# A new closing stage, an f32 first gather and reordered routing in a hybrid decoder step

## The chip, the cores and the metric

The kernel runs on one core of a Trainium2 chip. The metric is the device time of one execution in microseconds. The core has five engines with a queue each: TensorE (PE in the rows), VectorE (DVE), ScalarE (ACT), GpSimd (POOL) and SyncE (SP), which here only issues transfers. They are coupled by semaphores alone. TensorE writes to eight banks of an accumulation memory (`bank[0]` to `bank[7]`), from which VectorE and ScalarE read.

## The reference, cut to what matters

One decoder layer runs over 288 tokens of width 1024: 256 prompt tokens and 32 sample tokens. After an attention sub-layer and a memory sub-layer comes the mixture of experts, and a last layer norm:

```
tok    = concat(xp, xs)                           # 288 x 1024, f32
logits = tok @ w_router + b_router                # 32 experts
top_val, top_e = top_k(logits, 4); gates = softmax(top_val)
for each expert e, in blocks of its tokens:
    gate, up = split(x_e @ w_gu[e] + b_gu[e])     # 1024 -> 2 x 1024
    act = (min(up, clipped) + 1) * gate * sigmoid(1.702 * gate)
    y_e = act @ w_down[e] + b_down[e]             # 1024 -> 1024
ffn = sum over the four experts of gate * y_e
out = layer_norm(alpha * tok + ffn) * ln3_g + ln3_b
```

The weights of one expert are 12 MB, of all 32 some 400 MB. They are read once.

## The kernel before

**Stages.** The attention and memory sub-layers fill the first 405 us. They end in a layer norm whose result `x2T` holds the tokens turned: features in partitions, tokens in columns. Then comes the routing, then a loop over blocks of at most 32 tokens of one expert (51 blocks in this run), then the closing stage.

**Routing.** The norm's last part is spread over the engines: VectorE multiplies pairs of feature blocks by the inverse root (`scale_pair`), ScalarE applies scale and shift block by block (`layer_norm`, L1683) and signals `norm_done`. In its middle, after four blocks, ScalarE runs `router_exps`. TensorE makes the logits (L984 ahead of the root, then L988 and L990), waits for the mask of the four best experts from VectorE (`mask16`, L2266), and makes the ranks of the tokens within their experts (L998 to L1002). VectorE turns the ranks into block counts (L2272 to L2286) and signals `route_ready`. After the ranks, `turn_tokens` turns `x2T` back in six half tiles, in `TOKEN_ORDER`: tile 0, 1 and the samples, first halves first. ScalarE copies each to bf16 (`token_first`), VectorE takes the remainder (L2234), ScalarE rounds that too (`token_second`), and VectorE and GpSimd take the third part (L454, L455). So `tokn` and `toks` hold the tokens as three bf16 parts that sum to f32. ScalarE also keeps them times alpha in f32, `acc` and `acc2` (`token_scaled`, signal `token_acc`). TensorE waits for all of this ahead of `gather(0)` (L1062, L1064), which picks the first expert's tokens by products with a 0/1 matrix from GpSimd (`pick`). Then it turns the gates' selection (`turn_sel`, L1071). ScalarE copies the gathered tokens (`gathered`), GpSimd makes the bias operand (L1394), and the first block starts (L1090, L1095).

VectorE makes the gates after its third parts (L2295 to L2305), and after them sorts the 30 experts other than the first two by their block counts into `order`, on 900 elements of one partition (L2313 to L2344), and signals `order_ready`.

**The weights stream.** SyncE issues the chunks of 1 MB, twelve for an expert, into a ring of 18 slots (12 in `ring`, 6 in `area`). Chunks 10 and 11 wait for `x2_used`, which TensorE signals after the turns, because they overwrite `x2T`. Chunks 16 and 17 wait for `order_ready`. Every later chunk waits until TensorE has used its slot in the last block of the expert before (`slot_free`). Experts with many blocks are seated between those with few.

**A block.** TensorE multiplies the gathered tokens by the first weights (L1095), adds the outputs of the block before to the totals by products (L1034, L1037), gathers for the next block (L1062), turns the activations (L1107) and multiplies by the second weights (L1118). VectorE and ScalarE work between.

**The closing stage.** `combine_last` adds the last block's outputs. VectorE adds them to `acc` (L2391), takes the statistics of tile 0 and tile 1 (L2398, L2400), copies the samples from four groups of partitions to one (L2421) and takes theirs. ScalarE makes each root as exp(-0.5 ln(x)) (L1843, L1845) and normalises (L1852); GpSimd and VectorE multiply by `ln3_g` and add `ln3_b` (L1423 to L1429, L2431, L2433), and three stores write the result.

Of the kernel before, what the change touches and what calls it, by code (L numbers as in the profile page):

```python
# [31 lines left out]
P = 128  # L32
# [120 lines left out]
def build(nc, A, O):  # L153
    ctx = ExitStack()
    with ctx:
# [77 lines left out]
        acc = carve(area, 4608, 3, D)  # L233
# [8 lines left out]
        token_rest = [area[:, at:at + 512] for at in (8704, 9216, 9728, 10240, 10752, 8192)]  # L242
# [25 lines left out]
        key, val = area[0:1, 16224:16224 + REST], area[0:1, 16256:16256 + REST]  # L268
        place = area[0:1, 16288:16288 + REST]
        cmp_s = carve(area, 13760, REST, REST)[0:1]  # L270
        who_s = carve(area, 10240, REST, REST)[0:1]
# [12 lines left out]
        ln3 = carve(ring, 6 * SLOT, 2, D)  # L284
# [59 lines left out]
        router_go = sem("router_go")  # L344
        token_high = sem("token_high")
        token_mid = sem("token_mid")
        tokens_ready = sem("tokens_ready")
# [22 lines left out]
        added = sem("added")  # L370
        fin_var = sem("fin_var")
# [32 lines left out]
        POOL_THIRDS, DVE_THIRDS = (0, 2, 1), (4, 3, 5)  # L404
# [106 lines left out]
        def _(pe):  # L511
# [458 lines left out]
            def turn_tokens(c, h):  # L970
                a, r = CHUNKS[c]
                if c < 2:
                    last, full = turn_blocks(("tok", c, h), [x2T[:, b, a:a + r] for b in range(4 * h, 4 * h + 4)])
                else:

                    ps, full = open_fill(("tok", c, h))
                    for q in range(4):
                        b = 4 * h + q
                        for j in range(REPS):
                            last = pe.matmul(ps[r * j:r * j + r, P * q:P * q + P], x2T[:, b, a:a + r], C("ident"), start=True, stop=True)  # L980
                last.then_inc(full, 1)

            ps, full = open_fill(("lg",))
# [8 lines left out]

            pe.wait_ge(zeroed, 11)
# [11 lines left out]
            for n, i in enumerate(TOKEN_ORDER):  # L1005
                c, h = divmod(i, 2)
                pe.wait_ge(norm_done, KB + 4 * h + 4)
                if n >= 4:
                    pe.wait_ge(token_acc, n - 3)
                turn_tokens(c, h)  # L1010
            pe.wait_ge(*last_fill())
            pe.sem_inc(x2_used, 1)
            pe.sem_inc(picked, 1)

            for c in range(3):
                for h in range(2):
                    await_read(pe, ("tok", c, h))
            pe.wait_ge(token_acc, 6)
            for name in (("lg",), ("rank",)):
# [1446 lines left out]
```

## Time and profile before

| | |
|---|---|
| Median of 3 executions | 1421.66 us (1419.51 to 1423.37) |
| Profiled execution | 1420.86 us |
| Its span, first to last instruction | 1419.1 us |
| Mean granted TensorE clock | 0.936 of 2.4 GHz |
| Busy: TensorE products, its loads, VectorE, ScalarE, GpSimd | 86%, 48%, 30%, 22%, 18% |
| Moved by transfers | 481.73 MB, 339 GB/s mean |

The span is what the rows are in: microseconds from the first instruction. Busy shares are means over stages with different limits, so the rows are read by stage. In a timeline row the first number is the start, the second the time from there to the end of the last instruction in the row, `x8` the number of instructions, and the bracket the idle time ahead and what ended it.

### The profile page before, as it was taken

To read this page: it belongs to the slowest core of one execution; us is meant where nothing else is said; L and a number is where in the kernel's file an instruction comes from. 1 tells how busy PE (TensorE), PEld (TensorE's weight loads), DVE (VectorE), ACT (ScalarE), POOL (GpSimd) and SP (SyncE) were. 2 spreads that over 40 slices of the span, in tenths; PEclk is the share of its full clock that TensorE was granted. 3 is DMA by queue.
4 is the path that set the end of the run, shared out by engine and by line. 5 is a ranking of instruction groups with operands and counts; after the bars stand their busy time and mean duration, and the time that the engine had idled before them with its cause. 6 is when DMAs were issued, how large, how long until landed. Compare 5 with 4: busy or idle time off the path is not lost.

```text
span 1419.1 us, 33850 instructions
## 1 busy us (share of the span) xinstructions
PE 1217.5 (86%) x13196; PEld 680.5 (48%) x13197; DVE 423.2 (30%) x920; ACT 307.2 (22%) x619; POOL 249.2 (18%) x541
## 2 busy tenths in 40 slices
PE   8999999988877989898987979878797887978873
PEld 6787767776553535344542524334342342424321
DVE  3336632333445322222321312212221221312215
ACT  0035433222143212111211112111120111211114
POOL 2000010000113312222221212122131221212112
PEclk9999999999988999999998989899898998989886
DMA  9426695335974998989899999999999999999994
GB/s 309 134 79 241 209 320 188 119 119 208 353 294 190 415 416 340 419 345 419 361 419 418 416 418 418 418 419 416 416 419 418 418 418 416 417 419 418 419 417 164
DMA packets 117500, 481.73 MB, mean 339 GB/s; under 512 B 8042, under 2 KB 40978, under 8 KB 84466
## 3 DMA queue, kind: packets, MB, share of 16 engines
q1 hardware_dynamic: 115682, 475.50, 84.4%
q0 software_dynamic: 1728, 5.53, 1.1%
q8 instruction: 28, 0.46, 0.1%
q10 hardware_dynamic: 48, 0.13, 0.0%
q14 instruction: 14, 0.11, 0.0%
HBM read 475.49 MB, written 5.64 MB: 339 GB/s over the span
## 4 chain that ended last, share of the span: by engine, by line
PE 45%; DMA 26%; SPq 15%; DVE 7%; issue 4%; ACT 3%; DVEq 0%; ACTq 0%
DMA ring<-in_w_down 14%; PE bank L1095 13%; PE bank L539 13%; SPq L1190 10%; DMA area<-in_w_down 6%; PE bank L1118 6%; SPq L1188 4%; PE bank L529 3%; PE bank L548 3%; DVE area L2360 2%; DMA ring<-in_w_gu 2%; DMA area<-in_w_gu 2%; ACT area L1448 1%; PE bank L893 1%; DMA ring<-in_cache_mem_v 1%
## 5 line engine op out<-in xcount | busy, mean ns | idle before, releaser
L1095 PE MATMUL bank<-ring,area 128*32 128x512 f32 x2192 | 286.1, 653 | 62.9 <-DMA ring<-in_w_gu 62.9
L2371 DVE TENSOR_SCALAR area<-bank 128x256 f32<-128x256 f32 x51 | 21.7, 425 | 716.2 <-PE bank L1095 716.2
L1448 ACT ACTIVATE area<-bank 128x256 f32<-128x256 f32 (+5 forms) x303 | 125.1, 446 | 449.4 <-PE bank L1118 200.5
L1095 PEld LDWEIGHTS bank<-ring,area 128*32 128x32 f32 x2192 | 70.3, 114 | 247.2 <-DMA ring<-in_w_gu 139.2
L1095 PE MATMUL bank<-area 128*32 128x512 f32 x1072 | 140.1, 647 | 34.2 <-DMA area<-in_w_gu 34.2
L539 PE MATMUL bank<-ring 128*128 128x288 f32 x640 | 158.3, 410 | 3.0 <-DMA ring<-in_w_in 1.3
L1118 PE MATMUL bank<-ring,area 128*32 128x256 f32 x2240 | 132.9, 381 | 22.9 <-DMA ring<-in_w_down 15.9
L2360 DVE TENSOR_TENSOR area<-area,bank 128x512 f32<-128x512 f32 (+1 forms) x255 | 143.8, 627 | 5.5 <-PE bank L1034 5.5
L539 PEld LDWEIGHTS bank<-ring 128*128 128x128 f32 x640 | 122.4, 192 | 37.5 <-DVE ring L1876 1.4
L1402 POOL TENSOR_SCALAR area<-consts,area 128x128 f32<-128x128 f32 x156 | 123.1, 799 | 11.1 <-POOL area L1398 11.1
L1823 ACT ACTIVATE area<-area 128x256 f32<-128x256 f32 x51 | 21.3, 417 | 469.6 <-DVE area L2371 469.6
L1394 POOL COPY area<-area 96x32 bf16 x52 | 11.5, 222 | 624.1 <-PE bank L1064 624.1
L1118 PEld LDWEIGHTS bank<-ring,area 128*32 128x32 f32 x2240 | 78.6, 109 | 68.6 <-DMA ring<-in_w_down 26.9
L1095 PEld LDWEIGHTS bank<-area 128*32 128x32 f32 x1072 | 34.7, 113 | 125.6 <-DMA area<-in_w_gu 75.0
L1062 PEld LDWEIGHTS bank<-area 128*128 128x128 bf16 x2496 | 75.2, 96 | 25.4 <-issue 17.6
L1062 PE MATMUL bank<-area 128*128 128x32 bf16 x2496 | 80.3, 177 | 7.6 <-ACT area L1448 7.6
L1064 PE MATMUL bank<-area 96*128 96x32 bf16 x416 | 73.0, 177 | 0.0
L1118 PE MATMUL bank<-area 128*32 128x256 f32 x1024 | 60.4, 381 | 8.2 <-DMA area<-in_w_down 4.9
L1823 ACT ACT_TABLE_LOAD x51 | 65.4, 1283 | 1.4 <-issue 0.5
L1034 PE MATMUL bank<-area 32*128 32x256 f32 x832 | 63.5, 422 | 0.6 <-ACT area L1448 0.6
L1390 POOL TENSOR_SCALAR area<-consts,area 128x32 bf16<-128x32 f32 x156 | 54.7, 367 | 11.2 <-POOL area L1385 11.2
L1034 PEld LDWEIGHTS bank<-area 32*128 32x128 f32 x832 | 40.2, 198 | 22.7 <-issue 20.8
(235 smaller groups left out, 1089.2 us busy)
## 6 DMA issues: line engine op xcount, KB each, us to landing
ring<-in_w_gu SPq DMA_DIRECT2D x170, 1024.0 KB, 19.2
ring<-in_w_down SPq DMA_DIRECT2D x88, 1024.0 KB, 22.5
area<-in_w_gu SPq DMA_DIRECT2D x86, 1024.0 KB, 19.6
area<-in_w_down SPq DMA_DIRECT2D x40, 1024.0 KB, 22.6
ring<-in_w_in SPq DMA_DIRECT2D x12, 1024.0 KB, 9.8
ring<-in_w_mkv SPq DMA_DIRECT2D x8, 1024.0 KB, 7.9
ring<-in_cache_k SPq DMA_DIRECT2D x16, 512.0 KB, 6.9
ring<-in_cache_v SPq DMA_DIRECT2D x16, 512.0 KB, 5.5
```

Of the source, the lines that this page charges most:

```text
L539: last = pe.matmul(ps[:, 0:n], w[:, k, col:col + P], src[:, k, 0:n], start=(k == 0), stop=(k == KB - 1))
L1034: return pe.matmul(bank[at][:, col:col + 256], selT[rows, P * c:P * c + P], y_s[rows, :], start=True, stop=True)
L1062: pe.matmul(bank[0][:, CAP * m:CAP * m + CAP], tokn[:, part, c, P * m:P * m + P], pick[:, c, :], start=(c == 0 and part == 0), stop=False)
L1064: last = pe.matmul(bank[0][:, CAP * m:CAP * m + CAP], toks[0:96, P * m:P * m + P], pick[0:96, 2, :], start=False, stop=True)
L1095: last = pe.matmul(bank[1][CAP * j:CAP * j + CAP, :], xgT[:, k, :], quarter(w, j), start=False, stop=(k == KB - 1))
L1118: last = pe.matmul(bank[2][CAP * j:CAP * j + CAP, 0:256], actT[:, r, CAP * i:CAP * i + CAP], w[:, r, 256 * j:256 * j + 256], start=(f == 0 ...
L1188: sp.dma_start(dst, gu_src(e, j)).then_inc(s, 16)
L1190: sp.dma_start(dst.rearrange("p (r n) -> p r n", r=2), dn_src(e, j - KB)).then_inc(s, 16)
L1402: pool.tensor_scalar(gpick[:, c, :], C("diag4" if c == 2 else "slot4"), rcol[:, c:c + 1], gcol[:, c:c + 1], ALU.is_equal, ALU.mult).then_i ...
L1448: return act.activation(out, in_, ACT.Copy, scale=scale)
L1823: act.activation(sig_s, gate_s, ACT.Sigmoid, scale=SW_ALPHA).then_inc(sig_ready, 1)
L2360: dve.tensor_tensor(a, a, ps, ALU.add).then_inc(added, 1)
```

## The change

The diff has three parts.

*Routing.* The first three half tiles are turned ahead of the ranks, and their scaled copies are put into the middle of the norm on ScalarE. The turned tiles have banks of their own (`TOKEN_BANK`). TensorE gets products whose results are not read (`idle_products`), 16 ahead of the logits, 4 and 6 around the products that seat the experts. The sorting runs in 32 partitions and ends in two small products on TensorE (`order_full`). It stands ahead of the gates. The remainders and third parts stand behind the order, all on VectorE.

*First gather.* It multiplies the f32 `acc` and `acc2` by a f32 0/1 matrix instead of the three parts, and ScalarE divides by alpha in its copy. GpSimd's `ebias` waits for the bias products of the block before (`bias_used`), not for the gather.

*Closing stage.* The samples stay in their four groups of partitions; their mean and square are averaged over the groups by one product with `group_mean`. Roots are a reciprocal on VectorE and a square root on ScalarE, with one table. Normalising and scaling of tile 1 and the samples are two instructions on VectorE each. SyncE loads the scale and shift a second time for the samples' layout, in eight transfers. Stores are split in seven.

```diff
+            idle_products(16, 7)
             ps, full = open_fill(("lg",))
...
+            await_read(pe, ("lg",))
+            await_read(pe, ("sq", 1))
+            pe.wait_ge(norm_done, KB + 4)
+            for i in TOKEN_ORDER[:3]:
+                turn_tokens(i)
             pe.wait_ge(zeroed, 11)
             pe.wait_ge(route_ready, 1)
...
+            pe.wait_ge(norm_done, 2 * KB)
+            await_read(pe, ("rank",))
+            for i in TOKEN_ORDER[3:]:
+                turn_tokens(i)
+            idle_products(4, 0)
+            pe.wait_ge(seated, 1)
+            pe.matmul(bank[1][0:1, 0:REST], expert_id, seat_s, start=True, stop=True)
+            pe.matmul(bank[1][0:1, NE:NE + REST], own_count, seat_s, start=True, stop=True).then_inc(order_full, 1)
+            idle_products(6, 0)
+            pe.wait_ge(token_full, 6)
             pe.sem_inc(x2_used, 1)
             pe.sem_inc(picked, 1)
+            pe.sem_inc(bias_used, 1)
...
+            def idle_products(count, at):
+                for i in range(count):
+                    pe.matmul(bank[at][:, 0:P], C("ident"), C("one"), start=True, stop=True)
...
+            def gather_first():
+                pe.wait_ge(first_picked, 1)
+                pe.wait_ge(token_acc, 6)
+                for m in range(KB):
+                    for c in range(2):
+                        pe.matmul(bank[0][:, CAP * m:CAP * m + CAP], acc[:, c, P * m:P * m + P], first_pick[:, c, :],
+                                  start=(c == 0), stop=False)
+                    last = pe.matmul(bank[0][:, CAP * m:CAP * m + CAP], acc2[:, P * (m % 2):P * (m % 2) + P], first_pick_s[:, m // 2, :],
+                                     start=False, stop=True)
+                last.then_inc(picked, 1)
             pe.wait_ge(gates_ready, 1)
+            pe.wait_ge(token_read, 1)
             turn_sel().then_inc(sel_turned, 1)
+            gather_first()
+            pe.wait_ge(order_read, 1)
...
-            layer_norm(1, "y2", x2T, 24, 32, nothing, router_exps)
+            def first_half_in():
+                router_exps()
+                for i in TOKEN_ORDER[:3]:
+                    token_scaled(i)
+            layer_norm(1, "y2", x2T, 24, 32, nothing, first_half_in)
+            token_first(TOKEN_ORDER[0])
+            for i in TOKEN_ORDER[3:]:
+                token_scaled(i)
+            for i in TOKEN_ORDER[1:]:
+                token_first(i)
...
             act.wait_ge(sel_turned, 1)
             copy(selT, bank[3][:, 0:3 * P]).then_inc(selT_ready, 1)
+            gathered(0, 1.0 / ALPHA)
+            for i in TOKEN_ORDER:
+                token_second(i)
+            act.sem_inc(acc_ready, 1)
...
-                pool.wait_ge(picked, n + 2)
+                pool.wait_ge(bias_used, n + 1)
                 pool.tensor_copy(ebias[0:96, :], ...)
...
+            for i, name in enumerate(("ln3_g", "ln3_b")):
+                for j in range(REPS):
+                    sp.dma_start(ln3_s[NS * j:NS * j + NS, i, :],
+                                 A[name][:, 256 * j:256 * j + 256].broadcast_to([NS, 256])).then_inc(ln3_in, 16)
...
-            pool.wait_ge(ln3_in, 32)
+            pool.wait_ge(ln3_in, 16 * (2 + 2 * REPS))
             pool.wait_ge(fin_norm, 1)
+            pool.tensor_tensor(acc[:, 0, 0:512], acc[:, 0, 0:512], ln3[:, 0, 0:512], ALU.mult).then_inc(fin_pool, 1)
```

VectorE in the closing stage, in its new order (`step` and `settle` let each instruction finish ahead of one that reads it):

```diff
+            dve.tensor_tensor(acc2, acc2, bank[2][:, 256:512], ALU.add).then_inc(added, 1)
+            step(dve.bn_stats(up_s[:, 0:6], acc2))
+            step(dve.bn_aggr(moments(2), up_s[:, 0:6]))
+            dve.scalar_tensor_tensor(square, mean, mean, square, ALU.mult, ALU.add).then_inc(fin_part, 1)
             final_add(0)
             final_stats(0)
+            final_inverse(0)
+            dve.wait_ge(fin_sum, 1)
             final_add(1)
+            dve.wait_ge(fin_root, 1)
+            dve.scalar_tensor_tensor(small[:, 28:29], moments(0)[:, 0:1], -1.0, small[:, 24:25], ALU.mult, ALU.mult).then_inc(fin_scale, 1)
+            step(copy(moments(2), bank[3][:, 256:258]))
+            step(dve.scalar_tensor_tensor(square, mean, mean, square, ALU.mult, ALU.subtract))
+            step(dve.tensor_scalar(square, square, 0.0, -1.0, ALU.min, ALU.mult))
+            final_inverse(2)
             final_stats(1)
+            final_inverse(1)
+            dve.wait_ge(ln3_in, 16 * (2 + 2 * REPS))
+            final_apply(2, 2, acc2, ln3_s[:, 0, :], ln3_s[:, 1, :])
+            final_apply(1, 3, acc[:, 1, :], ln3[:, 0, :], ln3[:, 1, :])
+            dve.wait_ge(fin_norm, 2)
+            x = acc[:, 0, 512:D]
+            step(dve.tensor_tensor(x, x, ln3[:, 0, 512:D], ALU.mult))
+            dve.tensor_tensor(x, x, ln3[:, 1, 512:D], ALU.add).then_inc(fin_ready, 1)
```

Here `final_inverse` is an addition and a reciprocal of one column, and `final_apply` is two `scalar_tensor_tensor` over the tile, the second behind ScalarE's square root. On ScalarE `preload_act_table_set("sqrt_and_others")` stands behind the last block.

The new sorting on VectorE, behind the block counts:

```diff
+            step(dve.tensor_tensor(first_pick, ..., ALU.is_equal))
+            dve.tensor_scalar(first_pick_s.rearrange("p j n -> p (j n)"), C("diag4"), rankm[:, 2, 0:1], None,
+                              ALU.is_equal).then_inc(first_picked, 1)
+            step(dve.scalar_tensor_tensor(key, counts, 64.0, key_base, ALU.mult, ALU.add))
+            step(dve.tensor_tensor(count_s, C("ident", 0, NE, NE), nxf[0:NE, :], ALU.mult))
+            step(dve.tensor_tensor(own_s, C("ident", FIRST, NE, NE), key, ALU.mult))
+            step(dve.tensor_reduce(own_count, count_s, AX, ALU.add))
+            step(dve.tensor_reduce(own_key, own_s, AX, ALU.add))
+            step(dve.tensor_scalar(cmp_s, key, own_key, None, ALU.is_gt))
+            step(dve.tensor_reduce(place, cmp_s, AX, ALU.add))
+            dve.tensor_scalar(seat_s, C("seat", 0, REST, NE), place, None, ALU.is_equal).then_inc(seated, 1)
+            token_remainder(TOKEN_ORDER[0])
```

## Rows read from the trace of the kernel before

**Rows 1.** The page's forty slices, DMA: busy tenths, one digit for a slice of 35.5 us.

```profile
DMA  9426695335974998989899999999999999999994
```

**Rows 2.** Stretches (us): length, busy us of each engine (instructions), PEclk, DMA share, GB/s.

```profile
548.00:552.00 4.00, 4.00 (x60) 2.17 (x56) 0.00 (x0) 1.67 (x2) 1.50 (x4) 1.00 0.01 2
```

**Rows 3.** Timeline of TensorE, 413 to 437: start, length, line, operation, operands, count, [idle before].

```profile
413.16 1.06 PE L988 MATMUL bank<-consts,area 128*128 128x32 f32 x4 [4.48 <-DVE area L2224]
...
418.55 1.97 PE L529 MATMUL bank<-consts,ring 128*128 128x128 f32 x8
...
420.44 1.60 PE L980 MATMUL bank<-consts,ring 128*32 128x128 f32 x32
...
421.98 0.66 PE L529 MATMUL bank<-consts,ring 128*128 128x128 f32 x4
...
433.55 0.32 PE L1062 MATMUL bank<-area 128*128 128x32 bf16 x6 [7.65 <-ACT area L1448]
...
435.04 0.88 PE L1071 MATMUL bank<-consts,area 128*128 128x128 f32 x3
...
436.81 7.94 PE L1095 MATMUL bank<-ring,area 128*32 128x512 f32 x64
```

**Rows 4.** Timeline of VectorE, 419 to 444.

```profile
419.04 0.25 DVE L2272 SCALAR_TENSOR_TENSOR area<-bank,area 128x96 f32<-128x96 f32 x1
...
420.69 0.14 DVE L2286 CAST area<-area 1x1 int32<-1x1 f32 x1
...
432.15 0.17 DVE L2295 RECIPROCAL small<-small 128x3 f32<-128x3 f32 x1
...
434.30 0.28 DVE L2305 SCALAR_TENSOR_TENSOR area<-consts,area 128x128 f32<-128x128 f32 x1
...
443.80 0.17 DVE L2344 CAST area<-area 1x32 int32<-1x32 f32 x1
```

**Rows 5.** Timeline of ScalarE, 413 to 436.

```profile
413.80 2.18 ACT L1683 ACTIVATE ring<-ring,vec 128x288 f32<-128x288 f32 x4 [1.35 <-DVE ring L2127]
...
431.35 1.39 ACT L1448 ACTIVATE area<-bank 128x512 f32<-128x512 f32 x3
...
435.24 0.38 ACT L1448 ACTIVATE area<-bank 128x256 f32<-128x256 f32 x1 [2.50 <-PE bank L1064]
```

**Rows 6.** Timeline of GpSimd, 430 to 437.

```profile
430.13 0.39 POOL L1385 TENSOR_TENSOR area<-area,consts 128x3 f32 x1 [0.41 <-issue]
...
435.38 0.93 POOL L1394 COPY area<-area 96x32 bf16 x1 [2.78 <-PE bank L1064]
```

**Rows 7.** Half-microsecond stretches; PEclk is the granted clock, 1.00 is 2.4 GHz.

```profile
411.00:411.50 0.50, 0.00 (x0) 0.00 (x0) 0.50 (x1) 0.50 (x1) 0.49 (x1) 0.82 0.99 410
...
421.50:422.00 0.50, 0.50 (x21) 0.29 (x9) 0.50 (x2) 0.14 (x1) 0.00 (x0) 0.94 0.91 377
...
438.50:439.00 0.50, 0.50 (x8) 0.17 (x4) 0.50 (x1) 0.00 (x0) 0.50 (x1) 0.87 0.00 0
```

**Rows 8.** The tail, 1396 to 1419: timelines of VectorE, GpSimd, SyncE; issues, KB, us to landing.

```profile
1396.12 1.42 DVE L2391 TENSOR_TENSOR area<-area,bank 128x256 f32<-128x256 f32 x4 [5.51 <-PE bank L1034]
...
1397.56 1.29 DVE L2398 BATCH_NORM_STATS2 area<-area 128x6 f32<-128x512 f32 x2
...
1402.91 5.18 DVE L2421 COPY area<-area 32x256 f32<-32x256 f32 x4
...
1415.41 1.21 DVE L2433 TENSOR_TENSOR area<-area,ring 32x1024 f32<-32x1024 f32 x1
...
1402.56 2.34 POOL L1423 TENSOR_TENSOR area<-area,ring 128x1024 f32<-128x1024 f32 x1 [9.46 <-ACT area L1852]
...
1380.44 1.20 SPq L1244 DMA_DIRECT2D ring<-in_ln_b  x1
...
ring<-in_ln_b SPq DMA_DIRECT2D x1, 512.0 KB, 15.7
...
out_y_prompt<-area SPq DMA_DIRECT2D x2, 512.0 KB, 2.6
```

More of the change, by code:

```diff
@@ L968, in _, with turn_tokens @@
             norm_sums(1)
-            def turn_tokens(c, h):
+            def turn_tokens(i):
+                c, h = divmod(i, 2)
                 a, r = CHUNKS[c]
[L972 to L978, printed above, removed]
+                ps = bank[TOKEN_BANK[i]]
+                for q in range(4):
+                    b = 4 * h + q
+                    if c < 2:
+                        last = pe.transpose(ps[:, P * q:P * q + P], x2T[:, b, a:a + r], C("ident"))
+                    else:
                         for j in range(REPS):
                             last = pe.matmul(ps[r * j:r * j + r, P * q:P * q + P], x2T[:, b, a:a + r], C("ident"), start=True, stop=True)
-                last.then_inc(full, 1)
+                last.then_inc(token_full, 1)
+            def idle_products(count, at):
+                for i in range(count):
+                    pe.matmul(bank[at][:, 0:P], C("ident"), C("one"), start=True, stop=True)
+            idle_products(16, 7)
             ps, full = open_fill(("lg",))
@@ L1089, in expert_block @@
                 for j in range(REPS):
-                    pe.matmul(bank[1][CAP * j:CAP * j + CAP, :], ebias[0:96, :], quarter(bgu, j), start=True, stop=False)
+                    last = pe.matmul(bank[1][CAP * j:CAP * j + CAP, :], ebias[0:96, :], quarter(bgu, j), start=True, stop=False)
+                last.then_inc(bias_used, 1)
                 pe.wait_ge(xg_ready, n + 1)
@@ L2222, in _ @@
             dve.wait_ge(stored, 16 * 2)
+            step(dve.tensor_reduce(expert_id, C("tri", rows=NE), AX, ALU.add))
+            step(dve.tensor_scalar(key_base, C("iota", FIRST, NE, NE), -1.0, 64.0, ALU.mult, ALU.add))
+            settle()
+            step(dve.tensor_scalar(expert_id, expert_id, -1.0, P - 1.0, ALU.mult, ALU.add))
             ps = await_fill(dve, ("lg part",))
@@ L2385, in _, with moments @@
             n = dve.snap(blocks_done)
+            def moments(c):
+                return small[:, 16 + 2 * c:18 + 2 * c]
             def final_add(c):
                 for j in range(REPS):
[L2389 removed]
+                    dve.wait_ge(comb, n * 5 + 1 + REPS * c + j + 1)
                     a = acc[:, c, 256 * j:256 * j + 256]
[L2391 removed]
+                    step(dve.tensor_tensor(a, a, bank[LAST_BANK[c][j]][:, 0:256], ALU.add))
@@ new lines, in final_apply @@
+            def final_apply(c, i, x, gamma, beta):
+                settle()
+                step(dve.scalar_tensor_tensor(x, x, moments(c)[:, 0:1], gamma, ALU.subtract, ALU.mult))
+                settle()
+                dve.wait_ge(fin_root, i)
+                dve.scalar_tensor_tensor(x, x, small[:, 24 + c:25 + c], beta, ALU.mult, ALU.add).then_inc(fin_ready, 1)
+            dve.wait_ge(added, n * 5 + 1)
+            dve.wait_ge(comb, n * 5 + 1)
+            dve.tensor_tensor(acc2, acc2, bank[2][:, 256:512], ALU.add).then_inc(added, 1)
@@ L2413, in _ @@
             final_add(1)
-            final_scale(0)
-            dve.wait_ge(added, n * 5 + 9)
-            final_stats(1)
-            dve.wait_ge(comb, n * 5 + 9)
-            dve.tensor_tensor(acc2, acc2, bank[LAST_BANK[0][0]][:, 256:512], ALU.add).then_inc(added, 1)
-            dve.wait_ge(added, n * 5 + 10)
-            for j in range(REPS):
-                step(copy(acc[0:NS, 2, 256 * j:256 * j + 256], acc2[NS * j:NS * j + NS, :]))
-            final_scale(1)
-            settle()
-            final_stats(2)
```

251 lines of the change are left out of this document (100 added, 151 removed).

## The prediction

> **What bounds the kernel now.** I read the page's forty slices first, then the share of the DMA engines by stretch, and last the order of time around the two places that the diff touches. The slices show the weights stream at nine tenths and more in most slices from the fourteenth to the last but one [rows 1]. A stage bound by its transfers gains nothing from faster arithmetic, so the question is when the stream can start and what comes after it. It is not free at its head: the next two chunks wait for the order of the experts, which VectorE ends at 443.97 [rows 4], and later the transfers all but stop at 548 to 552 [rows 2]. There SyncE waits until TensorE releases a slot, by taking the first chunk in an expert's last block. The stream hangs on the start of the first block, and each later release follows at a fixed distance. So I take every microsecond by which the second block starts earlier as one off the end. The reader is to see there that a stage can be bound by transfers and still move whole with the compute that starts it.
>
> Ahead of the first block TensorE mostly waits: 4.48 us for the logits, 7.65 us for the thirds of the token tiles, and the first block's products start at 436.81 [rows 3]. Behind the stream is a serial tail: the first add of it is at 1396.12 and the last step ends at 1416.62 [rows 8], of a span of 1419.1.
>
> **Clock.** The granted clock goes from 2.4 to 1.2 GHz at 411.3, within TensorE's pause that began at 408.7, and comes back at 421.6, after ranks and turns without a hole from before 418.55 on; it is low again at the start of the first block and back at 438.6 [rows 7]. The low level doubles a turned tile: eight 128x128 take 1.89 us start to start before the next kind begins, or 0.236 each, where four at the high level take 0.66 with their latency, about 0.11 each [rows 3]. The first block's 64 products take 7.94 us [rows 3], and 1.8 us of it, 436.8 to 438.6, lie at the low level [rows 7]: warm they are 0.9 shorter, 7.0.
>
> **The change, ahead of the first block.** An f32 product is issued as two instructions (the 4 of L988 are the two of its loop), a turn as one.
> - 16 idle products are 32 instructions of 0.11, 3.5 us, from 408.7 to 412.2. The logits come at 413.16, so the pause hides them. If they ran at 0.236 they would take 7.6 and hold up the logits by 3.1. I take 3.5, as the clock was high when the pause began. The logits' products (1.06 and 0.34 cold) then save 0.6.
> - The first three half tiles are turned once four norm blocks are done: ScalarE's four end at 415.98 [rows 5]. Warm they take 0.5+0.5+1.0 = 2.1 us (cold 1.89+1.60 = 3.5 [rows 3]), so they end at 418.1. Today's ranks end as the first turn starts, 418.55 [rows 3], and could now end at 417.95; behind the turns they end at 418.7, and VectorE takes them at 418.75 against 419.04 [rows 4]. Its part up to the count is 1.8 us (419.04 to 420.83 [rows 4]): 420.55. Cold it is 422.0.
> - ScalarE puts three scaled copies ahead of its last four norm blocks. Queued behind them are those norm blocks, and behind these the second half of the turns. The copies wait for the turned tiles and end at 418.9; four blocks of 2.18 in all [rows 5] end at 421.1. Then 2.1 us of turns to 423.2, and the second three copies end by 424.0.
> - VectorE: pick masks and the new order in 32 partitions, some ten small operations. The old ones on 900 elements of one partition are gone. At about 0.2 each (the smallest rows of [rows 4] are 0.14 to 0.25) they end at 422.5. One remainder, 0.7, then the gates, 432.15 to 434.58 or 2.5 us [rows 4]: ready at 425.75. The old order ended at 443.97 [rows 4]; the new one ends near 427, so the next two chunks go out 17 us earlier. It costs nothing, as they are not wanted before expert 1.
> - TensorE: 8 idle instructions, the seats, 12 more, 2.6 us behind the turns at 423.2: 425.9, just at the gates. Cold they are 5, and then they are the path. SyncE's release and GpSimd's first selection are queued behind them. GpSimd takes 6.2 us from its first subtraction (430.13) to the end of the expert's bias (436.31), of which 2.8 are a wait for the gather [rows 6]; without it 3.4, so it is ready at 429.4, hidden by the gather with 2.5 to spare. The weight chunks behind that release come about when they do now.
> - Turning the gates' selection: 0.88 cold [rows 3], taken 0.5: 426.4.
> - **The f32 gather.** 24 products, 48 instructions with a full 128x128 load each, against 56 in bf16, of which six take 0.32 with their latency and the next kind starts 0.16 behind the first. No row has the f32 kind warm. Bounds: 0.03 each as in the bf16 gather, 1.4 us, and 0.265 as L988 cold, 12.7 us [rows 3]. The nearest row in load and clock is the warm turn, 0.11: 5.3 us. It ends at 431.9. Moving 32 columns instead of 128 can only help if the load doesn't set the pace.
> - ScalarE's copy of 0.38 [rows 5]: the first block starts at 432.4 instead of 436.81, 4.4 earlier, and 0.9 shorter: 5.3.
>
> The thirds of the tiles move behind the order. ScalarE's six second parts come after its gather copy: eight copies of some 0.55 (a copy of 512 and two of 256 columns take 1.39 [rows 5]), 432.4 to 436.9, and the last third part ends 0.7 later, 437.6. The first block's products end at 439.4, so they cover this by 1.8 us; were that cover gone, each late microsecond would be lost. Today these parts stand ahead of the gather: the last token copies run from 431.35 [rows 5].
>
> The Trainium skill ("TensorE: Matmul & The Clock Gate", Part 4: PE-mode transpose) says that turns don't count as busy for the clock. By that, turning tiles ahead of the ranks would not hold it, and the gather would be paid cold at 0.236: 11.3 instead of 5.3. The row of 421.6 [rows 7] bears against it: the clock rose after ranks, turns and small products, with 1.9 us of turns among them.
>
> **The change, behind the stream.** Today three roots, each behind loads of tables, follow one another, and four copies between partitions take VectorE from 1402.91 to 1408.09: 5.18 us, where four adds of as many columns take 1.42. GpSimd's multiply of 2.34 us lies beside them [rows 8], and I read the copies as held by it. Roots, loads and copies go. The new chain on VectorE, which is never long without work:
> sample add 0.4 from 1396.0; its statistics 0.9 (1397.3); four adds 1.4 (1398.7, by the four of 1.42); statistics 1.3 and 0.2, inverse 0.4 (1400.7); four adds 1.4 and the bias of the scale (1402.3); samples' inverse, five small ones, 1.0 (1403.3); statistics and inverse of tile 1, 1.9 (1405.3); samples' two of 0.43 (1406.2); tile 1, two of 1.24 (1408.8, priced as the 1024 columns of L2433 at 1.21); half of tile 0, 1.4 (1410.3). Then a store of 256 KB: 2.3 us, taken a little under the 2.6 of 512 KB [rows 8], and 0.5 of end: 1413.1. The extra loads of the last scale and shift are eight of 32 KB, behind the one issued at 1380.44 that lands 15.7 us later, at 1396.1 [rows 8]; they are wanted at 1403. At the stream's rate they are 0.6 us. I add 0.6 for one of the small scalings being caught behind GpSimd (bounds 0 and 2.3, two halves of its 2.34): 1413.7. Gain 5.4, with bounds 3.5 and 6.5.
>
> **Sum.** 5.3 + 5.4 = 10.7 off the profiled execution's 1420.86 (span 1419.1 and 1.8 around it) gives 1410.2. The median is 0.8 above that execution: 1411.0.
>
> **Rivals.**
> - *The clock falls in the routing all the same* (0.22). TensorE still has holes of 2.1 us at 413.9 and of 2.4 at 418.7, and the fall of 411.3 came 2.6 after the last product. If it falls there, the turns, the idle products (5 for 2.6) or part of the gather are cold: 2 to 6 us back, 3.5 in the middle. 1414.5, and with the whole gather cold 1417.
> - *The stream does not follow* (0.08). The shares near one speak for it, the gaps against it. Then only the tail's gain is left: 1416.3.
> - *A cheap gather* (0.10): with 0.05 an instruction 2.9 us less there, of which GpSimd's readiness at 429.4 leaves some 2.6: 1408.4, and with nothing caught in the tail 1407.8.
> - *The small loads bound the tail* (0.03), the other side. If the eight loads don't pipeline but land one after another, all of them hold GpSimd's multiply and VectorE's scaling. From the last landing 7.8 us remain (as above from 1405.3 to 1413.1), and the stream's end is 5.3 earlier, so the span is 1396.1 + 8t + 7.8 - 5.3 = 1398.6 + 8t: beyond the 1419.1 of now if t is over 2.6 us. For: a store of 512 KB by itself takes 2.6 [rows 8]. Against: the stream's loads overlap (a full share of the engines), and these have a thirty-second of a chunk's bytes. At t = 3.3 the span is 1425.0, the time 1427.6.
> - *Both gains mostly gone* (0.05): first half cold and tail caught twice: 1418.5.
>
> The forecast has the rest, 0.52.
>
> **Range.** Below, the cheap gather, no catch, and half a microsecond more in the tail: 1407. Above, the cold routing and the stream that does not follow: 1416.5. What a measurement can tell from no change is 0.3%, 4.3 us, so same is 1417.4 to 1425.9: 0.05 from the last rival and some of the cold ones, 0.06 in all. Slower 0.03; faster 0.91.
>
> **What would show it.** After: granted clock high from 405 to 440 (else the first rival); logits' products at 413.2 and the ranks near 418; 48 gather instructions spread over some 5 us just before the first block's products; those at 432.4 and in 6.9 us; SyncE's wait for the order gone or a few us; the gap that is now at 548 to 552 about 5 us earlier; no copies of several us in the tail, and its last scaling at 1405.0 if the stream's end moves as the second block does. A first block that starts no earlier, or a gap that stays, makes the prediction wrong.

## The result

The changed kernel takes 1416.71 us in the median of 12 executions, the kernel before 1421.51 in 12 beside them. The ratio is 0.9965 (95% interval 0.9958 to 0.9972), 4.8 us faster. The forecast was 1411.0 and the range 1407.0 to 1416.5. The sign is right; the size is less than half, and the time lies above the range.

The profiled execution of after has a span of 1414.9 us, against 1419.1. The gain is nearly all at the end, and the routing lost 2.4 us. Below, "warm" is a granted clock of 2.4 GHz and "cold" one of 1.2. The profiles differ by up to 3.7 us in when they reach the routing, so I measure from a common mark, the start of the norm's last sums. Here it is in both kernels, in the kernel before with the second block's first products, up to which I measure; start, length, line, operation, operands and count, as in [rows 3]:

```profile
407.08 1.40 PE L796 MATMUL bank<-partial,consts 128*128 128x288 f32 x4
...
452.42 7.08 PE L1095 MATMUL bank<-ring,area 128*32 128x512 f32 x64
```

TensorE in the kernel after, from that mark to the second block:

```profile
407.23 1.40 PE L807 MATMUL bank<-partial,consts 128*128 128x288 f32 x4
408.47 3.73 PE L998 MATMUL bank<-consts 128*128 128x128 f32 x32
...
413.78 0.63 PE L1006 MATMUL bank<-consts,area 128*128 128x32 f32 x4 [1.38 <-DVE area L2244]
...
416.75 1.94 PE L988 MATMUL bank<-consts,ring 128*128 128x128 f32 x8 [2.14 <-ACT ring L1710]
418.62 1.94 PE L992 MATMUL bank<-consts,ring 128*32 128x128 f32 x32
420.49 0.26 PE L1021 MATMUL bank<-area 128*128 128x32 bf16 x3
...
423.65 1.97 PE L988 MATMUL bank<-consts,ring 128*128 128x128 f32 x8 [2.40 <-ACT ring L1710]
425.55 1.94 PE L992 MATMUL bank<-consts,ring 128*32 128x128 f32 x32
...
430.93 0.49 PE L1094 MATMUL bank<-consts,area 128*128 128x128 f32 x3
431.25 0.53 PE L1103 MATMUL bank<-area 128*128 128x32 f32 x4
...
435.86 1.00 PE L1103 MATMUL bank<-area 128*128 128x32 f32 x4
...
437.22 0.62 PE L1126 MATMUL bank<-area 96*32 96x512 bf16 x4
437.76 9.52 PE L1132 MATMUL bank<-ring,area 128*32 128x512 f32 x64
...
454.95 7.08 PE L1132 MATMUL bank<-ring,area 128*32 128x512 f32 x64
```

Set beside [rows 3]: the 16 idle products fill the pause ahead of the logits as forecast (3.73 us for 32 instructions). Behind them little is as forecast. The first eight turns take 1.87 us to the next kind, the low clock's price, and stand ahead of the ranks, which start at 420.49; in the kernel before, the ranks were done at 418.55. The second turns (423.65, 425.55) are cold too. The gather's first four instructions take 0.53 us and its last group of four 1.00. The first block's products start at 437.76 and take 9.52, against 436.81 and 7.94.

The granted clock says why. Half-microsecond stretches of after, columns as in [rows 7]:

```profile
415.00:415.50 0.50, 0.00 (x0) 0.00 (x0) 0.47 (x5) 0.50 (x3) 0.00 (x0) 0.94 1.07 442
...
429.00:429.50 0.50, 0.50 (x8) 0.32 (x6) 0.00 (x0) 0.50 (x2) 0.00 (x0) 0.91 0.00 0
...
435.50:436.00 0.50, 0.50 (x6) 0.50 (x6) 0.00 (x0) 0.00 (x0) 0.00 (x0) 0.92 1.02 418
...
442.50:443.00 0.50, 0.50 (x8) 0.12 (x4) 0.46 (x1) 0.48 (x2) 0.00 (x0) 0.76 0.04 16
```

A value between 0.50 and 1.00 is a stretch in which it changes. It falls to 1.2 GHz near 415.4, comes back near 429.1, falls again near 435.9 and is back near 442.7. The third row is the one to look at: TensorE and its weight loads are busy for all of the half microsecond in which the clock falls. It had been busy with the f32 gather since 431.25.

VectorE in after, where the logits wait, and where it takes the ranks:

```profile
412.82 0.27 DVE L2239 TENSOR_REDUCE area<-consts 32x1 f32<-32x128 f32 x1 [1.11 <-ACT area L1688]
...
413.29 0.43 DVE L2244 TENSOR_TENSOR area<-bank,area 128x288 f32<-128x288 f32 x1
...
421.29 0.26 DVE L2290 SCALAR_TENSOR_TENSOR area<-bank,area 128x96 f32<-128x96 f32 x1 [1.73 <-PE bank L1025]
```

Three small operations that I had not priced at all, of which the first is shown, stand between the inverse root and the logits' scaling (L2244). The last row answers to the first of [rows 4]: 421.29 for 419.04, after a wait of 1.73 us for the ranks.

The stream follows the second block. The last 16 weight products begin 941.25 us after the second block before, 940.09 after, and between 939.2 and 941.3 in eleven other traces (that of the run without the early idle products has no row of its own for them). The gap of [rows 2] has moved back with it:

```profile
548.00:552.00 4.00, 3.80 (x73) 2.76 (x76) 0.71 (x2) 0.61 (x3) 2.54 (x4) 1.00 0.20 84
552.00:556.00 4.00, 4.00 (x44) 1.48 (x40) 0.00 (x0) 1.63 (x2) 1.44 (x5) 1.00 0.42 127
```

Behind the stream, VectorE, GpSimd, and the stores with their landing times:

```profile
1397.49 0.42 DVE L2442 TENSOR_TENSOR area<-area,bank 128x256 f32<-128x256 f32 x1 [5.84 <-PE bank L1057]
...
1406.18 1.26 DVE L2435 SCALAR_TENSOR_TENSOR area<-area,small,ring 128x256 f32<-128x256 f32 x1
1407.48 0.48 DVE L2438 SCALAR_TENSOR_TENSOR area<-area,small,ring 128x256 f32<-128x256 f32 x1
...
1409.19 1.28 DVE L2438 SCALAR_TENSOR_TENSOR area<-area,small,ring 128x1024 f32<-128x1024 f32 x1
...
1411.11 0.69 DVE L2472 TENSOR_TENSOR area<-area,ring 128x512 f32<-128x512 f32 x1
```

```profile
1404.55 1.26 POOL L1460 TENSOR_TENSOR area<-area,ring 128x512 f32<-128x512 f32 x1 [10.40 <-ACT area L1869]
1405.89 1.26 POOL L1462 TENSOR_TENSOR area<-area,ring 128x512 f32<-128x512 f32 x1
```

```profile
out_y_prompt<-area SPq DMA_DIRECT2D x2, 256.0 KB, 2.8
...
ring<-in_ln_b SPq DMA_DIRECT2D x4, 32.0 KB, 12.3
```

The copies of [rows 8] are gone; VectorE works from 1397.49 to the end of its last row, 1411.80, with hardly a hole. From the start of the last weight products to the end it is 25.43 us before (1393.67 to 1419.1) and 19.86 after (1395.04 to 1414.9): 5.6 us. The two spans differ by 4.2: 5.6 at the end and 1.2 in the stream, less 2.4 in the routing and 0.2 ahead of the mark.

### The profile page after: what moved, and what is told of

Its sections match the earlier page's. It is cut to its first block, busy times and chain, and to the rows that moved or that the text cites. A ratio compares the mean times of both kernels' runs of the same rounds, so it can differ in the third digit from the quotient of the medians.

```text
span 1414.9 us, 33894 instructions
## 1 busy us (share of the span) xinstructions
PE 1233.6 (87%) x13246; PEld 693.6 (49%) x13247; DVE 416.4 (29%) x934; ACT 298.0 (21%) x609; POOL 237.9 (17%) x536
## 4 chain that ended last, share of the span: by engine, by line
PE 47%; DMA 25%; SPq 16%; DVE 6%; issue 4%; ACT 2%; DVEq 0%; ACTq 0%
DMA ring<-in_w_down 14%; PE bank L1132 14%; PE bank L550 13%; SPq L1227 11%; DMA area<-in_w_down 6%; PE bank L1155 6%; SPq L1225 4%; PE bank L559 3%; PE bank L540 3%; DVE area L2379 2%; DMA area<-in_w_gu 2%; DMA ring<-in_w_gu 2%; PE bank L904 1%; PE bank L724 1%; DMA ring<-in_cache_mem_v 1%
## 5 line engine op out<-in xcount | busy, mean ns | idle before, releaser
L1435 POOL COPY area<-area 128x3 f32 x52 | 9.8, 188 | 627.9 <-PE bank L1094 627.6
L1132 PEld LDWEIGHTS bank<-area 128*32 128x32 f32 x1072 | 34.8, 114 | 125.4 <-DMA area<-in_w_gu 74.8
L1427 POOL TENSOR_SCALAR area<-consts,area 128x32 bf16<-128x32 f32 x156 | 54.8, 368 | 11.3 <-POOL area L1422 11.3
L1155 PEld LDWEIGHTS bank<-area 128*32 128x32 f32 x1024 | 35.6, 109 | 33.1 <-DMA area<-in_w_down 14.1
```

Source lines behind the costliest of these rows:

```text
L1132: last = pe.matmul(bank[1][CAP * j:CAP * j + CAP, :], xgT[:, k, :], quarter(w, j), start=False, stop=(k == KB - 1))
L1155: last = pe.matmul(bank[2][CAP * j:CAP * j + CAP, 0:256], actT[:, r, CAP * i:CAP * i + CAP], w[:, r, 256 * j:256 * j + 256], start=(f == 0 ...
```

## The experiments

Every run was timed beside the kernel before, with 5 to 12 executions of its own. The medians come from four groups of runs, in which the kernel before itself took 1420.9 to 1421.5; the ratio compares within a group. "Distance" is from the start of the norm's last sums to the second block's first product, from the one profiled execution: 45.34 us in the kernel before, 47.72 in the changed kernel, 40.0 by my working.

| run | time, us | ratio to before (95%) | distance | first block's products |
|---|---|---|---|---|
| changed kernel | 1416.7 | 0.9965 (0.9958 to 0.9972) | 47.72 | 9.52 |
| closing stage alone | 1416.4 | 0.9968 (0.9956 to 0.9981) | 45.45 | 7.97 |
| no late idle products | 1418.0 | 0.9985 (0.9976 to 0.9993) | 47.74 | 8.53 |
| the same again | 1418.3 | 0.9985 (0.9976 to 0.9994) | 49.29 | 9.74 |
| more idle products | 1414.5 | 0.9956 (0.9942 to 0.9971) | 43.86 | 9.76 |
| ranks first | 1413.1 | 0.9944 (0.9930 to 0.9958) | 44.12 | 9.59 |
| idle products in the gather | 1417.1 | 0.9968 (0.9956 to 0.9981) | 45.97 | 7.07 |
| the same again | 1415.3 | 0.9966 (0.9952 to 0.9979) | 46.14 | 7.07 |
| small operations moved | 1415.7 | 0.9962 (0.9949 to 0.9975) | 47.05 | 9.48 |
| no early idle products | 1417.4 | 0.9971 (0.9962 to 0.9980) | 47.50 | 9.32 |
| ranks first, moved, more idle | 1413.8 | 0.9949 (0.9935 to 0.9962) | 44.21 | 9.44 |
| that, and idle in the gather | 1411.5 | 0.9927 (0.9913 to 0.9941) | 41.12 | 7.07 |
| gather ahead of the gates' turn | 1412.1 | 0.9941 (0.9927 to 0.9954) | 42.28 | 7.97 |

A straight line through these thirteen rows has 0.9 us of time for each us of distance, by the medians and by the ratios, and single rows lie up to 1.4 us off it. So the distance is a fair measure of what the routing is worth, and differences of about 1 us in the times alone decide nothing. It also varies by itself: the two traces without the late idle products are of one kernel and differ by 1.55 us; in them the clock fell at different places.

**The closing stage alone.** On the kernel before, `combine_last`, the final functions, their loads and stores as in the changed kernel, and nothing else.

> The closing stage alone, put on the kernel before; routing and first gather as before. Theory A (the closing stage brings all of the measured 4.8 us, the routing part nothing or slightly less than nothing): from the last weight product to the end 18.8 us as in the changed kernel, against 24.3 before, so 1421.5 - 5.5 = 1416.0. Rival (both parts bring some, the closing stage is worth less by itself): 1418 to 1419.

It took 1416.4, and its span ends 20.38 us after the start of the last weight products, 5.1 less than before (the expectation counts from their end, 1.07 us later). So the closing stage brings all of what was measured. The routing part costs 0.3 us by the medians and gains 0.4 by the ratios, which is not told from nothing; by the distances it costs 2.3.

**Without the late idle products.**

```diff
-            idle_products(4, 0)
-            idle_products(6, 0)
```

> The changed kernel without the 4 and 6 idle products around the seats; the 16 ahead of the logits stay. Theory A (clock): these products help to bring the clock up at 429.1; without them the gather of 48 instructions runs at 0.236 instead of 0.112 for most of its length, up to 5.9 us more, less the 3 us of their place: time 1 to 3 us longer, 1418 to 1420. Rival B (place in TensorE's queue): they only stand in the way of the seats (1.9 us cold) and of the gates' turn (1.5 us), the clock comes back anyway because the turns run on: first block 2.5 to 3 us earlier, 1414.

It took 1418.0, and 1418.3 when it was repeated because the first trace had no longer distance:

> The changed kernel without the 4 and 6 late idle products, a second time: its trace had the second block where the changed kernel has it (47.7 us behind the norm's last sums) and its time was 1.3 us longer. Theory A (the late products pay for themselves by the clock, no more): 1416.7. If they bring something: 1418 again.

In the first trace the clock fell near 420.4, 10.6 us behind the mark, in the second near 422.9, 16.8 us behind it (and it had been low from 416.1 to 419.5). In both the gather then ran cold from its first product to its last. TensorE in the second trace:

```profile
426.51 0.90 PE L1092 MATMUL bank<-consts,area 128*128 128x128 f32 x3 [1.16 <-DVEq L2341]
...
437.42 0.62 PE L1124 MATMUL bank<-area 96*32 96x512 bf16 x4
437.96 9.74 PE L1130 MATMUL bank<-ring,area 128*32 128x512 f32 x64
```

From the gates' turn at 426.51 to the first block's bias at 437.42 are 10.9 us, where the changed kernel has 6.3 (430.93 to 437.22). The prediction had 11.3 for a wholly cold gather. Without the late idle products the time is 1.3 to 1.6 us longer by the medians, 2.8 by the ratios, whose intervals do not meet that of the changed kernel: so these products return more than the 3 us that they take, theory A of the first run holds and rival B is out for them. The clock stayed low for twenty microseconds, though TensorE had no hole from 426.5 on but a few tenths:

```profile
443.00:443.50 0.50, 0.50 (x8) 0.20 (x4) 0.42 (x1) 0.50 (x1) 0.00 (x0) 0.60 0.00 0
```

It came back 5.4 us into the first block's wide products, in the first trace 3.0 us into them. In these two traces the narrow products of the gather did not bring the clock back in 10.2 us.

**More idle products in the routing's holes.**

```diff
+            idle_products(5, 7)
             await_read(pe, ("lg part",))
...
+            idle_products(8, 7)
             pe.wait_ge(norm_done, KB + 4)
...
+            idle_products(8, 7)
             pe.wait_ge(norm_done, 2 * KB)
```

> The changed kernel with more idle products: 5 between the bias product and the logits, 8 between the logits and the first turns, 8 between the ranks and the second turns. Theory A (the holes let the clock fall at 415.0, and turns at the low clock cost 3.5 instead of 2.1 us twice, the late idle products 0.9): the clock stays at 2.4 GHz up to the turns, ranks 1.4 us earlier, first block 3 to 4 us earlier, 1413. Rival B (the work ahead of the ranks costs its place at any clock): the ranks come only slightly earlier and the time changes by less than 1 us, 1416 to 1417.

The clock stayed high up to 433.2, the turns took 2.0 us in each half, the ranks' products start 1.3 us earlier behind the mark, and the distance is 3.9 us shorter. The median fell by 2.3, to 1414.5. The intervals of the two ratios overlap, so it is the distance that speaks against rival B. The expected 1413 was not reached because the gather still lost the clock before its end, and the first block's products then took 9.76:

```profile
418.01 1.04 PE L988 MATMUL bank<-consts,ring 128*128 128x128 f32 x8
418.98 1.08 PE L992 MATMUL bank<-consts,ring 128*32 128x128 f32 x32
...
432.85 0.77 PE L1106 MATMUL bank<-area 128*128 128x32 f32 x4
...
434.51 9.76 PE L1135 MATMUL bank<-ring,area 128*32 128x512 f32 x64
```

**Ranks ahead of all turns.** The three scaled copies go behind the norm's last block on ScalarE, and on TensorE:

```diff
-            pe.wait_ge(norm_done, KB + 4)
-            for i in TOKEN_ORDER[:3]:
-                turn_tokens(i)
             pe.wait_ge(zeroed, 11)
             pe.wait_ge(route_ready, 1)
             ps, full = open_fill(("rank",))
...
+            pe.wait_ge(norm_done, KB + 4)
+            for i in TOKEN_ORDER[:3]:
+                turn_tokens(i)
             pe.wait_ge(norm_done, 2 * KB)
```

> The changed kernel with the ranks ahead of all turns again, and the three scaled copies behind the norm's last block on ScalarE. Theory A (clock only): the turns stay at the low clock, the ranks are no longer late by 2.2 us, but TensorE reaches the second turns later or at the same time: first block within 1 us of now, 1416 to 1417. Rival B (place): VectorE gets the ranks at 419.1 instead of 421.3 and ScalarE's norm ends 2 us earlier, so the first block starts 1.5 to 2.5 us earlier: 1414.5.

1413.1, 3.6 us faster than the changed kernel by the medians and 3.0 by the ratios, whose intervals just touch, and more than rival B had. Place and clock turned out to be one thing here. With the ranks first, the two halves of the turns follow one another without a hole, the clock comes back near 422.8 in them, and the second half and the late idle products are warm:

```profile
419.06 0.24 PE L1018 MATMUL bank<-area 128*128 128x32 bf16 x3 [3.85 <-DVE area L2280]
...
419.72 1.97 PE L988 MATMUL bank<-consts,ring 128*128 128x128 f32 x8
421.62 1.60 PE L992 MATMUL bank<-consts,ring 128*32 128x128 f32 x32
423.15 1.09 PE L988 MATMUL bank<-consts,ring 128*128 128x128 f32 x8
424.18 1.08 PE L992 MATMUL bank<-consts,ring 128*32 128x128 f32 x32
...
434.68 9.59 PE L1132 MATMUL bank<-ring,area 128*32 128x512 f32 x64
```

So the new place of the first half tiles costs 3.6 us of distance as the changed kernel stands: it keeps the ranks waiting behind cold turns, and it puts a hole of 2.4 us between the halves. With the place kept and the holes filled, the run before gave back as much (3.9). The two gains are the same microseconds, not two sums.

By the Trainium skill ("TensorE: Matmul & The Clock Gate", Part 4: PE-mode transpose), turns do not count as busy for the clock as products do. Of the 3.7 us from the ranks at 419.06 to the rise at 422.8, the eight turns at 419.72 fill 1.9, and plain products the rest (the samples' half tiles, L992, are products with the identity). The clock came back all the same, where the narrow gather, without a turn in it, did not bring it back in 10.2 us. The trace leans against the rule for f32 turns but does not settle it, as no run had turns alone.

**Idle products inside the f32 gather.** One of 128 columns behind each of the first seven groups.

```diff
                     last = pe.matmul(bank[0][:, CAP * m:CAP * m + CAP], acc2[...], first_pick_s[:, m // 2, :], ...)
+                    for i in range(1 if m < KB - 1 else 0):
+                        pe.matmul(bank[0][:, 384:512], C("ident"), C("one"), start=True, stop=True)
```

> The changed kernel with one idle product of 128 columns behind each of the first seven groups of the f32 gather. Theory C (the gather's own products, 32 columns each behind a full load, let the clock fall while TensorE has no hole, and the first block pays for it): the clock stays high to the first block's products, these take 7.0 instead of 9.5 us, the gather loses its cold last part (0.8) and gains 7 x 0.22 = 1.5: second block 1.5 to 2 us earlier, 1415. Rival D (the fall at 436 comes from something else, as the short hole between gather and first block): the clock falls the same, the time is 1.5 us longer, 1418.

The trace did as theory C had it: no fall, the first block's products in 7.07 us, the distance 1.75 shorter. The time did not show it (0.9968 against 0.9965). So it ran again:

> The changed kernel with idle products inside the f32 gather, a second time, because its trace had the second block 1.75 us earlier behind the norm and its time did not show that. If the trace is right (theory C), 1415 and again about 46.0 us from the norm's last sums to the second block; if the time was right, something behind the second block takes the gain back: 1417 at 46.0 us.

1415.3 and a distance of 46.14. The second ratio, 0.9966, does not show a gain either, so by the times the expected 1.5 us is not shown for this kernel; both traces have it. TensorE of the second run, the last products with `acc2` ahead of an idle product, the idle product (two instructions), and the first block:

```profile
436.73 0.39 PE L1105 MATMUL bank<-area 128*128 128x32 f32 x2
436.95 0.47 PE L1108 MATMUL bank<-consts 128*128 128x128 f32 x2
...
438.49 7.07 PE L1134 MATMUL bank<-ring,area 128*32 128x512 f32 x64
```

**The three small operations moved** ahead of VectorE's wait for the inverse root.

> The changed kernel with the three small preparing operations of the new sorting put ahead of VectorE's wait for the inverse root, where it idles 1.1 us. Theory A: they delay the logits' scaling by 0.55 us where they stand, and with it everything behind; moved, the logits and with them the first block come 0.5 us earlier: 1416.2. Rival (the delay is caught by another wait, as the clock or ScalarE's norm): no change, 1416.7.

1415.7, a distance 0.67 shorter. They now lie in the hole, and the logits' scaling follows the root at once (L2244 at 414.69, 5.42 us behind the mark, where the changed kernel has 6.06). The interval does not tell 1415.7 from 1416.7, and 0.67 us of distance is less than one kernel's two traces can differ by; what the trace does show is the logits' scaling 0.64 earlier and the first turns 0.62 earlier behind the mark.

**Without the 16 early idle products.**

```diff
-            idle_products(16, 7)
```

> The changed kernel without the 16 idle products ahead of the logits; the later ones stay. Theory A (the clock has fallen again by the first turns anyway): only the logits are cold, 0.5 us later, and the second block 0.5 us later: 1417.2. Rival (the clock, fallen 4 us earlier, also comes back earlier, while the first turns run): ranks and second turns warmer, second block 1 to 2 us earlier, 1415.5.

1417.4 and 47.50: by time 0.7 worse, by the trace 0.2 better, neither beyond the spread. The clock fell near 410.6 and was low from there to 427.6, so the rival is out. Theory A's 0.5 us did not come either: the logits were cold, but the first turns wait for ScalarE's norm and start 9.51 us behind the mark, where the changed kernel has 9.52. In the changed kernel as it is, these products bring no more than that.

**All three edits of the routing**: ranks first, small operations moved, 5 idle products ahead of the logits and 14 ahead of the ranks.

> Three edits together: ranks ahead of all turns, the three small operations moved, 5 idle products ahead of the logits and 14 between logits and ranks. Theory A and B together (both the clock and the place of the turns cost): ranks at 418.3 and warm turns behind them, first block 4 to 5 us earlier than in the changed kernel: 1412. Rival (the two are one gain, since with the ranks first the clock is back by itself before the second turns): no better than ranks first alone, 1413.

1413.8: no better than the ranks first alone, as the rival had it. The trace has TensorE at the gates' turn 1.6 us earlier and everything up to there warm. But the clock then fell at 429.8, in the middle of the gather, and gave it back:

```profile
429.50:430.00 0.50, 0.50 (x6) 0.50 (x5) 0.50 (x2) 0.00 (x0) 0.50 (x1) 0.79 1.00 401
```

**And with the idle products in the gather:**

> The kernel of the run before with the idle products inside the f32 gather as well. Theory C: first block's products in 7.0 instead of 9.5 us, second block 1.5 to 2 us earlier again: 1410.5. Rival D: 1.5 us longer, 1413.5.

1411.5, 0.9927 (0.9913 to 0.9941) of the kernel before: faster than both kernels, and by the medians 2.4 us better than the run before it (the intervals overlap by 0.0006), with a distance 3.1 shorter. The two differ in the seven idle products alone. Its granted clock is 1.00 in every half microsecond from 400 to 462. TensorE:

```profile
408.26 1.40 PE L807 MATMUL bank<-partial,consts 128*128 128x288 f32 x4
...
418.92 0.23 PE L1020 MATMUL bank<-area 128*128 128x32 bf16 x3
...
419.51 1.09 PE L988 MATMUL bank<-consts,ring 128*128 128x128 f32 x8
...
421.58 1.09 PE L988 MATMUL bank<-consts,ring 128*128 128x128 f32 x8
...
424.90 1.60 PE L998 MATMUL bank<-consts 128*128 128x128 f32 x12
426.78 0.55 PE L1096 MATMUL bank<-consts,area 128*128 128x128 f32 x3 [0.27 <-DVEq L2343]
...
434.64 7.07 PE L1136 MATMUL bank<-ring,area 128*32 128x512 f32 x64
```

**Fewer idle products, and the gather ahead of the gates' turn.** Three for six in the late group, four for seven inside the gather.

> From the fastest kernel so far (ranks first, clock held up to and through the gather, 1411.5): the gather ahead of the gates' turn, 3 late idle products for 6, and four inside the gather for seven. Theory (the clock holds with fewer, and the gather starts 1.2 us earlier): first block 1.5 to 2 us earlier, 1410. Rival (four are too few): the clock falls before the first block, whose products then take over 9 us, 1412 to 1413.

1412.1 and 42.28. The gather did start 1.5 us earlier behind the mark, but the clock fell at 428.4, half through it:

```profile
428.00:428.50 0.50, 0.50 (x7) 0.50 (x6) 0.50 (x2) 0.00 (x0) 0.00 (x0) 0.88 1.05 418
```

The rival had the fall and the time right, but not the price: the first block's products took 7.97 us, not over 9, because the clock was back 1.9 us into them. Four idle products in the gather did not hold the clock here. As fewer late ones and the new order came with them, this run does not show that their number alone is the reason.

## Why the prediction was wrong

By its own steps:

- *The closing stage* was right: forecast 5.4, measured 5.6 by the traces of the two kernels, 5.1 by the trace and 4.5 by the time of the closing stage alone (0.9968, interval 0.9956 to 0.9981). The catch behind GpSimd came in another place than I had put it. Not a small scaling but the samples' first full one waited: 1.26 us for 256 columns at 1406.18, where its second took 0.48, and it ended 0.3 us behind GpSimd's addition (1405.89 to 1407.15). It took 1.25 or 1.26 in all thirteen traces with the new closing stage, each time beside that addition; no run has it without one. The Trainium skill's "SBUF — State Buffer" (section SBUF: two separate sides) has VectorE's operations with two inputs in that memory exclude GpSimd's for the whole instruction; this row agrees with it. The eight small loads landed 12 to 14 us (medians) after an issue between 1383.7 and 1387.8, before GpSimd's first multiply had its input from ScalarE, and held nothing.
- *The stream follows the second block* was right, within 2.1 us in thirteen traces whose distances differ by 8.2. That rival is out. The stream was 1.2 us shorter in the trace of after than in that of before; that is within this scatter and luck, and it hid part of the error.
- *The three small operations* ahead of the logits were left out of the sum. They held the logits' scaling, and with it the norm and the first turns, by 0.6.
- *The first turns.* I priced them at 2.1 us warm; they took 3.7 (416.75 to 420.49). This is the step that failed first: the clock fell at 415.4, in the pause behind the logits (414.61 to 416.75), and I had named that rival with 0.22. It is one of the two dearest errors, because the ranks and ScalarE's copies stand behind it: VectorE took the ranks 14.06 us behind the mark, 11.67 by my working. I had called the ranks' delay a gain of 0.3; it was a loss of 2.1 (11.96 in the kernel before).
- *The second turns and the late idle products* were cold in part: TensorE came to the gates' turn 23.7 us behind the mark, forecast 18.8. Of these 4.9 us, 2.4 are the later start of the second turns (they wait for ScalarE's last norm blocks, and these for the copies of the cold first turns), 1.7 their low clock, and 0.8 the first of the late idle products at the low clock. The gates themselves were ready earlier, so TensorE's own queue was the path, as I had said it would be if cold. The run with the ranks first takes 3.6 us out of the distance, the one with more idle products 3.9.
- *The f32 gather's length* was right while warm: the groups of four and two follow in 0.67 us, 0.112 an instruction, forecast 0.11; the stretch from the gates' turn to the first block, with the gather's cold end in it, took 0.3 more than booked. That it loses the clock by itself was in neither forecast nor rivals. I had taken a TensorE without holes for one that keeps its clock, and booked the first block 0.9 us shorter than before; it was 1.6 longer. This is the other dear error, 2.5 us.

Added up behind the mark: 40.0 forecast for the second block, 47.72 measured, 7.7 us too optimistic: 4.9 up to the gates' turn, 0.3 from there to the first block and 2.5 in its products. The time is off by 5.7 (1416.7 against 1411.0). The experiments give back 0.7 (small operations), 1.6 to 1.75 (gather) and 3.6 (ranks first), one at a time; all of it together, with the early holes filled, 6.6, at a distance of 41.12. Of the last 1.1 us an estimate can blame the seven idle products that are needed for it (7 x 0.22 = 1.5). So the reckoning of the path was sound at the high clock and wrong about getting it.

The range was too narrow at its upper end. I had the price of the whole gather cold at 1417 and still stopped at 1416.5, and of the cold cases I had let only one step be cold, not the chain from the first turns to the first block.

## What to carry to other kernels

Where a stage is short and TensorE works in bursts, price the burst at both clocks and ask of each burst what the engine did before it; a cold burst ahead of a cheap product on the path (here the ranks) costs its whole length, so put the path's product first or keep the clock up. A busy row does not show a clock that is held: here it fell among products with few columns behind full weight loads, and seven wide products without use among them, 1.5 us of TensorE's time, made the distance 1.6 to 3.1 us shorter all the same. When a new preparation is called small, look which wait it is queued behind on its engine.

## What the runs showed of the hardware

- The clock fell within the f32 gather (32 columns a product, a full load each, 0.112 us an instruction), with TensorE and its loads busy all along, in six traces that reached it warm; with one product of 128 columns after every six instructions it held in three of three. With one after only every second six (and the gather ahead of the gates' turn) it fell in the one trace there is.
- It did not come back in 10.2 us of that gather run at the low clock (two traces). Low at the start of the first block, it came back 1.9 to 5.5 us into its wide products.
- Cold, the gather takes 0.213 us an instruction (10.2 for 48), a little less than the 0.236 of a cold turn.
- A VectorE scaling of 256 columns with two inputs took 1.26 us beside a GpSimd addition, and the next one, free of it, 0.48.
